# Square sums of seven heads in four column groups, and their inverse roots spread to all partitions through a 4 KB store and a repeated read

## Chip, cores and metric

One core of one Trainium2 chip. The metric is the device time of one execution in microseconds (us). TensorE is PE in the profile, VectorE DVE, ScalarE ACT, GpSimd POOL, SyncE SP; PEld is PE's loading of weights.

## Reference

One decoder layer for a prompt of 1024 tokens and eight single-token samples (T = 1032 columns together), eight heads of 128 value features. The part that matters here is the head-wise normalisation of the attention output and its merging with the pooled branch:

```
def head_rmsnorm(o, g):
    y = o * rsqrt(mean(square(o), axis=-1) + SUBLN_EPS) * g          # mean over the head's 128 features
attn_out = head_rmsnorm(o, subln_g) * (1.0 - lam_init)
g_pool, g_attn = split(sigmoid(gates), 2)
merged = g_pool * pool_out + g_attn * attn_out
x = layer_norm(alpha * x + (1 + g1) * (merged @ w_out))
```

Around it stand the projection of q, k, v, u and the gates, rotary turning of q and k, differential attention, and later a mixture of 16 experts.

## The kernel before

Everything is float32 in value; a product that must be exact to float32 is made of three matmuls over a high and a low half. The attention stage runs over the heads h = 0 to 7, and each head over eight steps i = 0 to 7, one for each block of 128 queries. Every engine has the same order written out by hand: the scores of block i, its maxima (DVE), exponentials (ACT), the combination of the two softmaxes (`combine`, DVE), the turning of the weights by PE into PSUM (`turn`), their split (`weights`, ACT then DVE) and the products with v (`product`, PE).

Between these PE works off the projection of the next head in 15 pieces of 344 columns, two or so in a step, called `filler`. In step 2 these are pieces 4 and 5, the second and third of k. ACT copies each piece out of PSUM (`take`); SP then sends its rows to their rotary partners in four small transfers (`swap`, L700) and after every third piece loads the next weight chunk of 512 KB (L662). DVE turns the pieces (`rope`).

The output O32 of head h - 1 (128 features on the partitions, 1032 tokens along them) is finished in the steps 0 to 2 of head h. ACT squares it into `sqr` in step 2. PE sums the squares over the partitions at the end of step 2 (`squares`, L1178): three matmuls with a 128 x 128 matrix of ones, so every partition holds the same sums. In step 3, behind its exponentials, ACT takes the logarithm of the three pieces and then the exponential of half of it (`inverse_rms`), with a table load before each of the two functions. DVE, at the end of step 3, makes three instructions over 128 x 1032 (`merge`): O32 times the gate (L2284), times `sqr` (L2288), and the sum with the pooled branch (L2290), which SP stores in step 4 (L718). Behind `merge` DVE goes on to step 4: the maxima (L2208), then the low half of the turned weights (L2227), for which PE's product 1 (L946) waits.

SP's other work in steps 3 and 4: `queries_stored` (L722) sends the eight sample queries of the next head to memory, transposed, as 1024 single floats; `queries_everywhere` (L730) waits for that and reads them to all partitions, into the same tile `sqr`. The last head's norm is made behind the loop.

Of the kernel before, what the change touches and what calls it, by code (L numbers as in the profile page):

```python
# [16 lines left out]
P = 128  # L17
# [4 lines left out]
T = SEQ + NS  # L22
# [131 lines left out]
def _build(nc, ctx, I, O):  # L154
# [74 lines left out]
    q_d = dram("q_d", [H, NS * P])  # L229
    x1_d = dram("x1_d", [T, D])  # L230
# [169 lines left out]
    sq_done, ms_ready, ln_done, rst_done = ev("sq_done", 1), ev("ms_ready", 3), ev("ln_done", 3), ev("rst_done", 1)  # L400
# [49 lines left out]
    mb_hi, mb_lo = Again(v_hi.sem, H), Again(qb_landed, 16 * H)  # L450
# [130 lines left out]
    SQBANK = (Sb[1], Sb[3], TB[0])  # L581
# [33 lines left out]
    def _(sp):  # L615
        with nc.allow_non_contiguous_dma(reason="small tables by feature"):
# [107 lines left out]
            def queries_everywhere(h):  # L724
                sp.wait_ge(q_st, 16 * (h + 1))
                if h >= 1:
                    qbc_used.wait(sp, h - 1, 1)
                if h >= 2:
                    merged.wait(sp, h - 2, 0)
                sp.dma_start(sqr[:, 0:1024], q_d[h:h + 1].to_broadcast([P, NS * P])).then_inc(qb_landed, 16)  # L730

# [82 lines left out]
            for h in range(H):  # L814
                for i in range(8):
                    if i == 1:
                        rows_stored(h)
                        if h == H - 1:
                            first_w_out()
                    if i == 3 and h < H - 1:  # L820
                        queries_stored(h + 1)
                    if i == 4 and h:
                        merged_stored(h - 1)
                    if i == 5:
                        if h < H - 1:
                            queries_everywhere(h + 1)
                        if h:
                            sp.wait_ge(mg_st, 16 * h)
                        else:
                            for b in range(2):  # L830
                                sp.wait_ge(pool_st[b], 16 * 4)
                        sp.dma_start(poolc, pool_d[h]).then_inc(poolc_landed, 16)
                        if h == H - 1:
                            first_columns()
                        sT_done.wait(sp, h, 0)
                        pages(h, cv, v_landed)
                    for g in step_pieces(h, i):
                        piece_loads(g)
# [102 lines left out]
    def _(pe):  # L941
# [162 lines left out]
        def scores(h, i):  # L1104
# [8 lines left out]
            if i == 4 and h:  # L1113
                ln_done.wait(pe, h - 1, 1)
# [12 lines left out]
        def turn(h, n):  # L1127
# [4 lines left out]
            if n == 1 and h:  # L1132
                ln_done.wait(pe, h - 1, 2)
# [33 lines left out]
        def squares(h):  # L1167

            sq_done.wait(pe, h, 0)
            if h < H - 1:  # L1170
                kt_copied.wait(pe, h + 1, 4)
                wt_lo.wait(pe, h + 1, 0)
            else:
                wt_lo.wait(pe, h, 9)
                o_copied.wait(pe, h, 3)
                exp_done.wait(pe, h, 7)
            for c in range(3):
                mm((SQBANK if h < H - 1 else SQLAST)[c][:, 0:PIECE], ones, sqr[:, c * PIECE:(c + 1) * PIECE], start=True, stop=True).then_inc(ms_ready.sem, 1)  # L1178

# [63 lines left out]
        for h in range(H):  # L1243
            for i in range(8):
# [38 lines left out]
                if i == 2:  # L1283
                    turn(h, 0)
                    filler()
                    filler()
                    if h:
                        squares(h - 1)
                if i == 3:
# [222 lines left out]
    def _(act):  # L1512
# [81 lines left out]
        def take(g):  # L1594
# [5 lines left out]
            if n == 2 and h:  # L1600
                act.wait_ge(q_st, 16 * h)
# [84 lines left out]
        def inverse_rms(h):  # L1686
            for c in range(3):
                ms_ready.wait(act, h, c)
                act_(sqr[:, c * PIECE:(c + 1) * PIECE], (SQBANK if h < H - 1 else SQLAST)[c][:, 0:PIECE], ACT.Ln, scale=1.0 / P, bias=const("eps")).then_inc(ln_done.sem, 1)
# [71 lines left out]
        for h in range(H):  # L1761
            for i in range(8):
# [26 lines left out]
                if i == 2:  # L1789
# [6 lines left out]
                    operands_v(h)  # L1796
                    filler()
                if i == 3:
                    exps(h, i)
                    if h:  # L1800
                        inverse_rms(h - 1)
# [273 lines left out]
    def _(dve):  # L2075
# [153 lines left out]
        def page_products(h):  # L2229
# [6 lines left out]
            dve.wait_ge(qb_landed, (h + 1) * 16)  # L2236
# [43 lines left out]
        def merge(h):  # L2280
# [6 lines left out]
            rst_done.wait(dve, h, 0)  # L2287
# [495 lines left out]
```

## Time and profile before

| | |
|---|---|
| runs | 1381.63 us median of 3 (1379.3 to 1381.98) |
| profiled execution | 1379.87 us, span 1378.0 us |
| PE busy | 1266.0 us, 92% of the span |
| PEld, DVE, ACT, POOL busy | 80%, 72%, 54%, 9% |
| chain that ended last | PE 69%, DVE 13%, DMA 5%, ACT 5%, SP's queue 4% |
| mean granted PE clock | 0.963 |

The chain is followed back from the last instruction, at each step to what released it. Shares are averages over stages; the change lies in the attention stage, from about 190 to 870 us, where the heads 0 to 6 repeat every 85.41 us.

### The profile page before, as it was taken

How to read it: one execution, taken by the hardware profiler on the slowest of the kernel's cores; microseconds unless marked ns; L12 is line 12 of the kernel's file. 1: busy time of each engine (PE TensorE's matmuls, PEld its weight loads, DVE VectorE, ACT ScalarE, POOL GpSimd, SP SyncE). 2: the span in 40 equal slices, each digit the busy share in tenths (PEclk: the TensorE clock that was granted, in tenths of full speed). 3: DMA queues.
4: the chain of work that ended last, by engine and by line, in shares of the span. 5: the costliest groups of instructions: out<-in, count | busy, mean ns of one | idle time of the engine just before them, and what ended most of it. 6: DMA issues, size and time to landing. Idle time of an engine off the chain costs nothing.

```text
span 1378.0 us, 25385 instructions
## 1 busy us (share of the span) xinstructions
PE 1266.0 (92%) x9166; PEld 1103.1 (80%) x9166; DVE 985.9 (72%) x1492; ACT 738.5 (54%) x1323; POOL 127.8 (9%) x95
## 2 busy tenths in 40 slices
PE   3799989999999999999999978999389999999966
PEld 3688989999999999999999875877278887888832
DVE  2533457577585875858757667799879998999948
ACT  1345333455454554545445554323358898998825
POOL 1533200000000000000000000000011111111042
PEclk9799999999999999999999998999679999999988
DMA  9787456234342343423334344363187989555776
GB/s 325 247 270 259 125 134 109 70 88 120 101 120 67 88 122 98 124 66 98 114 94 128 104 124 125 118 214 145 69 304 267 347 318 368 194 199 178 279 261 200
DMA packets 220326, 233.63 MB, mean 170 GB/s; under 512 B 26390, under 2 KB 193114, under 8 KB 220091
## 3 DMA queue, kind: packets, MB, share of 16 engines
q1 hardware_dynamic: 204971, 177.55, 42.0%
q0 software_dynamic: 6976, 25.23, 5.6%
q10 hardware_dynamic: 8280, 29.51, 5.4%
q8 instruction: 63, 1.03, 0.3%
q14 instruction: 36, 0.29, 0.1%
HBM read 177.20 MB, written 46.82 MB: 163 GB/s over the span
## 4 chain that ended last, share of the span: by engine, by line
PE 69%; DVE 13%; DMA 5%; ACT 5%; SPq 4%; issue 4%; POOL 1%; ACTq 0%; DVEq 0%; POOLq 0%
PE AB L1021 11%; PE AB L1025 10%; PE AB L1022 10%; PE S L946 5%; PE S L948 5%; PE S L947 5%; PE S L1121 4%; ACT F L1520 3%; PE T L1147 2%; DMA F<-in_w_e_up 2%; DMA F<-in_b_ada 2%; ACT R L1520 2%; PE OB L946 2%; PE OB L947 1%; PE OB L948 1%
## 5 line engine op out<-in xcount | busy, mean ns | idle before, releaser
L1520 ACT ACTIVATE R<-F 128x1024 fp32r<-128x1024 f32 (+4 forms) x306 | 292.6, 1003 | 76.0 <-DVE F L2106 41.4
L1021 PE MATMUL AB<-R 128*128 128x344 f32 x960 | 313.1, 330 | 1.2 <-ACT F L1520 1.2
L1022 PE MATMUL AB<-R 128*128 128x344 f32 x960 | 303.9, 320 | 0.0
L946 PE MATMUL S<-R 128*128 128x512 f32 x480 | 192.4, 401 | 1.9 <-ACT F L1520 1.6
L948 PE MATMUL S<-R 128*128 128x512 f32 x480 | 188.1, 392 | 0.0
L947 PE MATMUL S<-R 128*128 128x512 f32 x480 | 187.7, 391 | 0.0
L1021 PEld LDWEIGHTS AB<-R 128*128 128x128 f32 x960 | 181.2, 189 | 3.1 <-issue 3.0
L1022 PEld LDWEIGHTS AB<-R 128*128 128x128 f32 x960 | 181.6, 189 | 0.0
L1025 PE MATMUL AB<-R 128*128 128x344 f32 x960 | 171.6, 321 | 0.0
L1520 ACT ACTIVATE F<-AB 128x344 f32<-128x344 f32 (+3 forms) x129 | 59.0, 459 | 198.9 <-PE AB L1025 183.8
L1025 PEld LDWEIGHTS AB<-R 128*128 128x128 f32 x960 | 155.6, 188 | 0.0
L2721 POOL DMA_INDIRECT F<-h_d,idxs x32 | 49.8, 1557 | 1048.3 <-DVE idxs L2566 817.7
L1520 ACT ACTIVATE F<-S,sm 128x256 f32<-128x256 f32 (+7 forms) x128 | 93.6, 738 | 72.1 <-DVE sm L2208 42.0
L1520 ACT ACTIVATE R<-T 128x512 fp32r<-128x512 f32 (+1 forms) x112 | 63.4, 566 | 111.2 <-PE T L1147 79.9
L946 PEld LDWEIGHTS S<-R 128*128 128x128 f32 x480 | 90.6, 189 | 21.4 <-issue 3.4
L948 PEld LDWEIGHTS S<-R 128*128 128x128 f32 x480 | 90.4, 188 | 19.5
L947 PEld LDWEIGHTS S<-R 128*128 128x128 f32 x480 | 90.7, 189 | 17.7
L2227 DVE TENSOR_TENSOR R<-T,R 128x512 fp32r<-128x512 f32 (+1 forms) x80 | 50.6, 632 | 69.8 <-ACT R L1520 69.8
L2581 DVE TENSOR_TENSOR R<-F,R 128x1024 fp32r<-128x1024 f32 x64 | 78.1, 1221 | 19.4 <-ACT R L1520 19.2
L1520 ACT ACTIVATE F<-S 9x64 f32<-9x64 f32 (+4 forms) x165 | 59.6, 373 | 47.8 <-PE S L1025 24.2
L2583 DVE TENSOR_TENSOR R<-F,R 128x1024 fp32r<-128x1024 f32 x64 | 77.9, 1217 | 0.0
L2604 DVE TENSOR_TENSOR R<-F,R 128x1024 fp32r<-128x1024 f32 x64 | 75.2, 1216 | 1.1 <-ACT R L1520 1.1
(293 smaller groups left out, 2162.5 us busy)
## 6 DMA issues: line engine op xcount, KB each, us to landing
F<-in_w_ada SPq DMA_DIRECT2D x24, 1024.0 KB
F<-in_w_in SPq DMA_DIRECT2D x44, 512.0 KB, 4.5
F<-in_w_e_gate SPq DMA_DIRECT2D x16, 1024.0 KB, 6.2
F<-in_w_e_up SPq DMA_DIRECT2D x16, 1024.0 KB, 11.3
F<-in_w_e_down SPq DMA_DIRECT2D x16, 1024.0 KB, 11.1
y_d<-F ACTq DMA_DIRECT2D x32, 512.0 KB, 7.6
out<-F SPq DMA_DIRECT2D x24, 512.0 KB, 4.1
F<-F SPq DMA_DIRECT2D x192, 43.0 KB, 1.9
```

Of the source, the lines that this page charges most:

```text
L946: mm(out, w[0], m[1], start=start, stop=False)
L947: mm(out, w[1], m[0], start=False, stop=False)
L948: return mm(out, w[0], m[0], start=False, stop=stop)
L1021: mm(bank[:, 0:PIECE], whl[b][0][:, k, :], x[1][:, k, :], start=(k == 0), stop=False)
L1022: mm(bank[:, 0:PIECE], whl[b][0][:, k, :], x[0][:, k, :], start=False, stop=False)
L1025: last = mm(bank[:, 0:PIECE], whl[b][1][:, k, :], x[0][:, k, :], start=False, stop=(k == KC - 1))
L1121: mm(S[:, m * SEQ + a:m * SEQ + a + n], qhl[x][half, i * P:(i + 1) * P], khl[y][half, a:a + n], start=(x == 0 and y == 1), stop=(x == 0 an ...
L1520: return nc.scalar.activation(out, in_, func, **kw)
L2227: TT(wt[n % 2][1][:, cols], TB[0][:, cols], wt[n % 2][0][:, cols].bitcast(F32), ALU.subtract).then_inc(wt_lo.sem, 1)
L2581: TT(gu[b][1][:, k, 0:FF], raw_g[b][:, k, :], gu[b][0][:, k, 0:FF].bitcast(F32), ALU.subtract).then_inc(g_lo, 1)
L2583: TT(gu[b][1][:, k, FF:2 * FF], raw_u[b][:, k, :], gu[b][0][:, k, FF:2 * FF].bitcast(F32), ALU.subtract).then_inc(u_lo, 1)
L2604: TT(dn[b][1][:, c, :], raw_d[b][:, c, :], dn[b][0][:, c, :].bitcast(F32), ALU.subtract).then_inc(dn_lo, 1)
```

## The change

For the seven heads 0 to 6, PE sums the squares with a 128 x 32 matrix of ones in four matmuls of 258 columns. Each writes 32 other partitions of one PSUM bank, so that the quarter q of the tokens stands on the partitions 32q to 32q + 31. The place moves from behind piece 5 to between the pieces 4 and 5. ACT makes one logarithm and one exponential of 128 x 258, moved from step 3 (behind the exponentials) to step 2 (ahead of the taking of piece 5). SP then, in step 3, stores one row of each quarter (4 KB) to memory, waits until that has landed, and reads the 1032 values to all 128 partitions into `sqr`. DVE's `merge` waits for this read instead of ACT. The last head stays as it was.

```diff
-    sq_done, ms_ready, ln_done, rst_done = ev("sq_done", 1), ev("ms_ready", 3), ev("ln_done", 3), ev("rst_done", 1)
+    sq_done, ms_ready, ln_done, rst_done = ev("sq_done", 1), ev("ms_ready", 1), ev("ln_done", 1), ev("rst_done", 1)
...
             def queries_everywhere(h):
-                sp.wait_ge(q_st, 16 * (h + 1))
+                sp.wait_ge(q_st, 16 * max(2 * h, 1))
...
+            def rms_everywhere(h):
+                rst_done.wait(sp, h, 0)
+                sp.dma_start(rms_d[h].rearrange("(q n) -> q n", q=4), sqr[0:P:32, 0:QUARTER]).then_inc(q_st, 16)
+                sp.wait_ge(q_st, 16 * (2 * h + 3))
+                sp.dma_start(sqr, rms_d[h:h + 1].to_broadcast([P, T])).then_inc(qb_landed, 16)
...
+                    if i == 3 and h:
+                        rms_everywhere(h - 1)
                     if i == 3 and h < H - 1:
                         queries_stored(h + 1)
...
             sq_done.wait(pe, h, 0)
             if h < H - 1:
                 kt_copied.wait(pe, h + 1, 4)
-                wt_lo.wait(pe, h + 1, 0)
...
+                for q in range(4):
+                    last = mm(Sb[1][32 * q:32 * q + 32, 0:QUARTER], ones[:, 0:32], sqr[:, q * QUARTER:(q + 1) * QUARTER],
+                              start=True, stop=True, skip_group_check=True)
+                last.then_inc(ms_ready.sem, 1)
+                return
...
                     turn(h, 0)
                     filler()
-                    filler()
                     if h:
                         squares(h - 1)
+                    filler()
...
         def inverse_rms(h):
+            if h < H - 1:
+                ms_ready.wait(act, h, 0)
+                act_(sqr[:, 0:QUARTER], Sb[1][:, 0:QUARTER], ACT.Ln, scale=1.0 / P, bias=const("eps")).then_inc(ln_done.sem, 1)
+                ln_done.wait(act, h, 0)
+                act_(sqr[:, 0:QUARTER], sqr[:, 0:QUARTER], ACT.Exp, scale=-0.5).then_inc(rst_done.sem, 1)
+                return
...
                     operands_v(h)
+                    if h:
+                        inverse_rms(h - 1)
                     filler()
                 if i == 3:
                     exps(h, i)
-                    if h:
-                        inverse_rms(h - 1)
                     filler()
                     filler()
...
-            rst_done.wait(dve, h, 0)
+            if h < H - 1:
+                dve.wait_ge(qb_landed, 16 * (2 * h + 3))
+            else:
+                rst_done.wait(dve, h, 0)
             V(STT(out=O32, in0=sqr, scalar=sublng, in1=O32, op0=ALU.mult, op1=ALU.mult))
```

On PE, in step 2 of head 1, the program of before has the end of piece 5 (L1021 to L1025), the three sums (L1178) and the scores of step 3 (L1121):

```order
949 L1021 MATMUL AB<-R 128x344
950 L1022 MATMUL AB<-R 128x344
951 L1025 MATMUL AB<-R 128x344 x8
952 L1178 MATMUL S<-F,cst 128x344 x2
953 L1178 MATMUL T<-F,cst 128x344
954 L1121 MATMUL S<-R 128x512 x6
```

In the change the four sums (L1182 there) stand between the end of piece 4 and the start of piece 5 (L1030 to L1034 are its lines for the pieces, L1130 for the scores):

```order
933 L1031 MATMUL AB<-R 128x344
934 L1034 MATMUL AB<-R 128x344 x8
935 L1182 MATMUL S<-F,cst 32x258 x4
936 L1030 MATMUL AB<-R 128x344
937 L1031 MATMUL AB<-R 128x344
```

Piece 5 has moved behind the sums, and the scores of step 3 follow piece 5 directly.

On ACT, at the same place in before, the rows 167 to 177 are the taking of piece 4, v's operand, the taking of piece 5, the split of a weight chunk, the exponentials of step 3, the inverse roots with their two table loads, and the taking of the pieces 6 and 7:

```order
167 L1520 ACTIVATE F<-AB 128x344
168 L1520 ACTIVATE R<-F 128x1024
169 L1520 ACTIVATE F<-AB 128x344
170 L1520 ACTIVATE R<-F 128x1024
171 L1520 ACTIVATE F,sm<-S,sm 128x512 x2
172 L1520 ACT_TABLE_LOAD
173 L1520 ACTIVATE F<-S,cst 128x344 x2
174 L1520 ACTIVATE F<-T,cst 128x344
175 L1520 ACT_TABLE_LOAD
176 L1520 ACTIVATE F<-F 128x1032
177 L1520 ACTIVATE F<-AB 128x344 x2
```

In the change:

```order
167 L1532 ACTIVATE F<-AB 128x344
168 L1532 ACTIVATE R<-F 128x1024
169 L1532 ACT_TABLE_LOAD
170 L1532 ACTIVATE F<-S,cst 128x258
171 L1532 ACT_TABLE_LOAD
172 L1532 ACTIVATE F<-F 128x258
173 L1532 ACTIVATE F<-AB 128x344
174 L1532 ACTIVATE R<-F 128x1024
175 L1532 ACTIVATE F,sm<-S,sm 128x512 x2
176 L1532 ACTIVATE F<-AB 128x344 x2
```

Both table loads now stand ahead of the taking of piece 5 (row 173) and of the exponentials of step 3 (row 175).

On SP, in the steps 2 to 5 of head 1 before: twelve transfers of the rotary swap (the last four are piece 5's), a weight chunk, the queries' store, the merged rows' store, a chunk, the queries' read:

```order
212 L700 DMA F<-F 32x344 x12
213 L662 DMA F<-in_w_in 128x8x128
214 L722 DMA q_d<-F 128x8x1
215 L718 DMA mg_d<-F 128x1032
216 L662 DMA F<-in_w_in 128x8x128
217 L730 DMA F<-q_d 128x1024
```

In the change:

```order
212 L701 DMA F<-F 32x344 x12
213 L663 DMA F<-in_w_in 128x8x128
214 L735 DMA rms_d<-F 4x258
215 L737 DMA F<-rms_d 128x1032
216 L723 DMA q_d<-F 128x8x1
217 L719 DMA mg_d<-F 128x1032
```

The new store stands directly behind the weight chunk, and the queries' store directly behind the new read.

## Rows read from the trace of the kernel before

**Rows 1.** Busy time by stretch: the same 30.60 us of heads 1 and 6; head 7
```profile
core 0: us, PE busy (x) PEld busy (x) DVE busy (x) ACT busy (x) POOL busy (x), PEclk, DMA share, GB/s
282.40:313.00 30.60, 30.60 (x205) 28.54 (x205) 24.57 (x43) 17.06 (x32) 0.00 (x0) 1.00 0.29 75
...
709.50:740.10 30.60, 30.60 (x206) 28.53 (x205) 24.50 (x43) 16.83 (x32) 0.00 (x0) 1.00 0.29 75
788.00:814.90 26.90, 22.89 (x155) 20.55 (x153) 16.84 (x27) 14.41 (x29) 0.00 (x0) 1.00 0.43 127
```

**Rows 2.** Timeline of PE, steps 2 to 4 of head 1: start, length, instruction
```profile
296.21 1.32 PE L1178 MATMUL S<-F,cst 128*128 128x344 f32 x4
297.37 0.74 PE L1178 MATMUL T<-F,cst 128*128 128x344 f32 x2
298.04 0.97 PE L1121 MATMUL S<-R 64*128 64x512 f32 x6
...
313.02 0.28 PE L946 MATMUL OB<-R 128*128 128x256 f32 x1
```

**Rows 3.** Timeline of PE, head 0: matmuls in four column groups, then a piece
```profile
257.97 1.06 PE L1204 MATMUL T<-F 128*8 128x128 f32 x32
258.96 0.43 PE L1021 MATMUL AB<-R 128*128 128x344 f32 x1
```

**Rows 4.** Timeline of ACT, steps 2 and 3 of head 1
```profile
292.97 1.05 ACT L1520 ACTIVATE R<-F 128x1024 fp32r<-128x1024 f32 x1
296.41 0.46 ACT L1520 ACTIVATE F<-AB 128x344 f32<-128x344 f32 x1 [2.39 <-PE AB L1025]
...
302.05 1.28 ACT L1520 ACT_TABLE_LOAD   x1
303.34 0.99 ACT L1520 ACTIVATE F<-S,cst 128x344 f32<-128x344 f32 x2
...
306.08 1.07 ACT L1520 ACTIVATE F<-F 128x1032 f32<-128x1032 f32 x1
```

**Rows 5.** Timeline of SP's queue, steps 2 to 4 of head 1
```profile
294.75 4.94 SPq L700 DMA_DIRECT2D F<-F  x8
299.79 0.54 SPq L662 DMA_DIRECT2D F<-in_w_in  x1
300.37 0.58 SPq L722 DMA_DIRECT2D q_d<-F  x1
```

**Rows 6.** DMA issues of the whole run: count, size, median us to landing
```profile
F<-F SPq DMA_DIRECT2D x192, 43.0 KB, 1.9
q_d<-F SPq DMA_DIRECT2D x8, 4.0 KB, 10.7
```

**Rows 7.** Landing of the swap transfer at 287.47, 1.49 us behind a chunk's issue
```profile
DMA to landing us min/median/max: 2.6/2.6/2.6
```

**Rows 8.** Landing of L730's read to all partitions at 192.74, head 0
```profile
DMA to landing us min/median/max: 3.6/3.6/3.6
```

**Rows 9.** Timeline of DVE, steps 3 and 4 of head 1
```profile
307.96 1.29 DVE L2288 SCALAR_TENSOR_TENSOR F<-F,sm 128x1032 f32<-128x1032 f32 x1
309.29 1.23 DVE L2290 TENSOR_TENSOR F<-F 128x1032 f32<-128x1032 f32 x1
310.44 1.49 DVE L2208 TENSOR_REDUCE sm<-S 128x2 f32<-128x1280 f32 x1
311.84 0.68 DVE L2227 TENSOR_TENSOR R<-T,R 128x512 fp32r<-128x512 f32 x1
```

**Rows 10.** Timeline of ACT, step 3 of head 7
```profile
803.58 0.69 ACT L1520 ACTIVATE F<-S,sm 128x512 f32<-128x512 f32 x1 [2.77 <-DVE sm L2206]
```

**Rows 11.** Timeline of DVE, step 3 of head 7
```profile
810.24 1.29 DVE L2288 SCALAR_TENSOR_TENSOR F<-F,sm 128x1032 f32<-128x1032 f32 x1 [2.37 <-ACT F L1520]
```

**Rows 12.** Chunk L662, queries' store behind it: landings, heads 1, 3, 4, 5, 6
```profile
DMA to landing us min/median/max: 4.1/4.1/4.1
DMA to landing us min/median/max: 8.3/8.3/8.3
DMA to landing us min/median/max: 9.0/9.0/9.0
DMA to landing us min/median/max: 6.3/6.3/6.3
DMA to landing us min/median/max: 9.1/9.1/9.1
```

More of the change, by code:

```diff
@@ L229, in _build @@
     q_d = dram("q_d", [H, NS * P])
+    rms_d = dram("rms_d", [H, T])
     x1_d = dram("x1_d", [T, D])
@@ L449, in _build @@
     off3_done, norm3_done = Again(comb.sem, 8 * H), Again(wt_hi.sem, 10 * H)
-    mb_hi, mb_lo = Again(v_hi.sem, H), Again(qb_landed, 16 * H)
+    mb_hi, mb_lo = Again(v_hi.sem, H), Again(qb_landed, 16 * (2 * H - 1))
     wo_hi, wo_lo = sem("wo_hi"), sem("wo_lo")
@@ L579, in late_after @@
         return [EARLY + 2 + n + (n > 5) + (n > 8) + e for e in range(2 if n in (5, 8) else 1)]
-    SQBANK = (Sb[1], Sb[3], TB[0])
+    QUARTER = T // 4
     SQLAST = (Sb[2], OB, TB[0])
@@ L1113, in scores @@
             if i == 4 and h:
-                ln_done.wait(pe, h - 1, 1)
+                ln_done.wait(pe, h - 1, 0)
             L = (i + 1) * P
@@ L1132, in turn @@
             if n == 1 and h:
-                ln_done.wait(pe, h - 1, 2)
+                ln_done.wait(pe, h - 1, 0)
             if n == 0:
@@ L1171, in squares @@
                 kt_copied.wait(pe, h + 1, 4)
-                wt_lo.wait(pe, h + 1, 0)
[L1173 to L1176, printed above, removed]
+                for q in range(4):
[3 more added lines that the diff above has]
+                return
+            wt_lo.wait(pe, h, 9)
+            o_copied.wait(pe, h, 3)
+            exp_done.wait(pe, h, 7)
             for c in range(3):
-                mm((SQBANK if h < H - 1 else SQLAST)[c][:, 0:PIECE], ones, sqr[:, c * PIECE:(c + 1) * PIECE], start=True, stop=True).then_inc(ms_ready.sem, 1)
+                mm(SQLAST[c][:, 0:PIECE], ones, sqr[:, c * PIECE:(c + 1) * PIECE], start=True, stop=True).then_inc(ms_ready.sem, 1)
         def page_rows(h):
@@ L1600, in take @@
             if n == 2 and h:
-                act.wait_ge(q_st, 16 * h)
+                act.wait_ge(q_st, 16 * max(2 * h - 2, 1))
             if n in (3, 6) and h:
@@ L1686, in inverse_rms @@
         def inverse_rms(h):
+            if h < H - 1:
[4 more added lines that the diff above has]
+                return
             for c in range(3):
                 ms_ready.wait(act, h, c)
-                act_(sqr[:, c * PIECE:(c + 1) * PIECE], (SQBANK if h < H - 1 else SQLAST)[c][:, 0:PIECE], ACT.Ln, scale=1.0 / P, bias=const("eps")).then_inc(ln_done.sem, 1)
+                act_(sqr[:, c * PIECE:(c + 1) * PIECE], SQLAST[c][:, 0:PIECE], ACT.Ln, scale=1.0 / P, bias=const("eps")).then_inc(ln_done.sem, 1)
             ln_done.wait(act, h, 2)
@@ L2235, in page_products @@
                 V(nc.vector.memset(os32, 0.0))
-            dve.wait_ge(qb_landed, (h + 1) * 16)
+            dve.wait_ge(qb_landed, 16 * max(2 * h, 1))
             dve.wait_ge(k_landed, (h + 1) * 256)
```

## Prediction

> **What bounds it now.** First the page's busy shares: PE has 92% of the span, no other engine over 80%. Then busy time by stretch, to see whether that holds at the change. In the 30.60 us that run from step 1 to step 4 of a head, PE is busy for 30.60 us in head 1 and in head 6, at full clock [rows 1]; the heads between read the same. In head 7, whose steps hold fewer pieces, PE is busy for 22.89 of 26.90 us. So in heads 1 to 6 a microsecond taken from PE comes off the time, if nothing that PE waits for comes later than PE then does. The timelines of the other engines show how far away such a thing is: PE starts product 1 of head 1 at 313.02 without idle time [rows 2], and DVE has finished its operand at 311.84 + 0.68 = 312.52 [rows 9]. This is 0.50 us of room, of which I give 0.15 to the hand-over between engines (my choice, between 0 and 0.50); 0.35 is left. That operand stands behind `merge` on DVE, and `merge` waits for the inverse roots. The room is the first number to hold against every delay.
>
> **What PE saves.** The three sums run from 296.21 to 298.04, 1.83 us [rows 2]; a float32 matmul is two rows. Four matmuls in four column groups are not in the trace at this size. The nearest row is the samples' product, also in four groups: 32 rows of 128 columns in 0.99 us, the start of the next piece included [rows 3]. That is about 0.03 us for 128 columns, so 8 rows of 258 columns take 8 x 258 / 128 x 0.031 = 0.50 us; with 0.1 us for entering I take 0.6. Below, 0.45 (no entering); above, 1.83, no saving (no overlap: 8 rows, each 258/344 of a sixth of today's 1.83). Saved: 1.83 - 0.6 = 1.23 us a head on PE.
>
> **What ACT does.** It has less to do, and that is worth nothing by itself, as it is 54% busy. What counts is the new place. ACT is free at 292.97 + 1.05 = 294.02 and takes piece 5 at 296.41 [rows 4]. Into this gap go two table loads of 1.28 us [rows 4], a logarithm and an exponential of 258 columns, 0.45 and 0.40 us by scaling (one third of 0.99 and 1.07 us, plus a start): the last ends at 294.02 + 1.28 + 0.45 + 1.28 + 0.40 = 297.4. Piece 5, now behind the sums, is ready at 296.41 + 0.6 = 297.0. So it is taken from 297.4 to 297.9, where it was 296.9. PE does not wait for this: the piece that reuses its bank comes some 5 us later. SP does.
>
> **What SP does.** The last four swap transfers of piece 5 fill half of the 4.94 us up to 299.69, so they begin at about 297.2 [rows 5]. Now they wait until 297.9; the chunk behind them is issued at 300.45 instead of 299.79, and the store of 4 KB at about 301.0. (ACT's result has then been there for 3.6 us. It is SP's order that holds the store, not ACT.) How long the store takes is the disputed price. A small transfer by itself lands after 1.9 us [rows 6]. One that was issued 1.49 us behind a chunk landed after 2.6 us, that is 4.1 us behind the chunk's issue, just when such a chunk lands [rows 7, 12]: it queued behind it. This store is queued 0.55 us behind a chunk, so I take the chunk's landing, 300.45 + 4.1 = 304.6. Bounds: 302.9 (not held by the chunk) and 305.3 (as much longer to memory as the row of 2.6 is longer than 1.9). The read to all partitions is like L730's, 3.6 us with little else in flight [rows 8]: from 304.65 to 308.25. DVE starts L2288 at about 308.35, where it was 307.96 [rows 9].
>
> **What this leaves, without more.** From L2288 the chain on DVE is as before: its operand of product 1 ends 4.56 us later (312.52 - 307.96), at 312.91, and PE can start at 313.06. It did at 313.02. PE's 1.23 us are given back whole as a wait at product 1, and a head is as long as before: +0.04 us, six times +0.2. The exact cover is an accident of two chains, so any further lateness of the read is paid in full: every microsecond is one microsecond of PE, and behind product 1 the scores, maxima and exponentials follow from PE again, so nothing catches up. With the bounds of the store this term lies between -1.2 and +0.8 us a head.
>
> **Head 7.** There ACT idles for 2.77 us ahead of the exponentials of step 3 [rows 10], from 800.8, so the inverse roots are done at 800.8 + 3.4 = 804.2. Store and read of 1.9 and 3.6 us give 809.8, and DVE, which waits until 810.24 for ACT today [rows 11], starts at about 809.9. That is -0.3 us; no queries are stored behind the read in this head. I take 0 with the six small terms above.
>
> **What comes behind the read.** The queries' store of 1024 single floats, which stood behind the chunk, is now issued directly behind the read. It lands after 10.7 us [rows 6], for 4 KB. What it does to the transfer ahead of it can be read from the chunks, the same size as the read: a chunk with this store right behind it landed after 4.1 us in head 1 and 4.2 in head 2, but after 8.3, 9.0, 6.3 and 9.1 us in heads 3 to 6 [rows 12]. Nobody waited for the chunk at once, so this cost nothing. DVE waits for the read at once. Four times of six the lateness was 2.2 to 5.0 us, 4.1 in the mean. The read has larger rows, 8 for each of 16 engines instead of 64, so an engine that is behind has fewer left to do while the floats pass; I take three late heads of six: 3 x 4.1 = 12.3 us. Bounds: none (0) and all six (24.6).
>
> The queries' store moves back by 4.5 us with all this, and the merged rows' store, the queries' read and the pooled rows behind it land 2 to 4 us later. Their first user is some 5 us away today; I cost it at nothing, and at up to 1 us a head if that cover goes.
>
> **Sum.** Against the profiled execution's own 1379.87 us: +0.2 - 0.3 + 12.3, rounded to +12, gives 1392 us. The median of the runs shown is 1.8 us above that execution; I leave the number as it is. About 0.2% (2.8 us) is what a measurement of this kernel can tell from no change.
>
> **The rivals.**
> - *None late.* The read lands after 3.6 us in every head, in spite of the floats behind it. For it: heads 1 and 2 of the chunk. Against it: the other four. Then only the terms near zero are left: 1380, between 1377 and 1383.
>  The Trainium skill, "DMA: Bandwidth & Descriptors", section "Queues, rings and completion order", has a completion count wait for every earlier write of its DMA engine; a later store would then not hold it back, which speaks for this rival. The trace differs for the chunk: four of six landed late with only later writes behind them.
> - *Faster.* Store and read together take less than 5.9 us. DVE then reaches L2288 unhindered at 306.7 (307.96 less the 1.23 us by which PE and all that follows it are earlier), and PE keeps its saving: 6 x 1.23 + 0.7 in head 7 = 8 us, 1372. For it: a swap of 1.9 us and a read of 3.6 make 5.5. Against it: the chunk 0.55 us ahead of the store on the same queue.
>  By the same page, section "Anatomy of one DMA", a transfer costs about 2.0 us and its bytes over 436 GB/s, fitted there for GpSimd's path; store and read would take 5.2 us, and this rival would hold. The rows of 2.6 and 3.6 us lie above this.
> - *No overlap of the column groups.* The sums take 1.83 us; piece 5 is ready at 298.2 and everything on SP's way is 0.8 us later, 6 x 0.8 = 5 us on top of the forecast: 1397. Against it: four groups do overlap in the row of the samples' product.
>
> **Chances.** Some heads late, about 1392, from 1384 to 1404: 0.52. None late: 0.26. Faster: 0.17. No overlap: 0.05. So faster by over 0.2% has 0.17, within 0.2% 0.26, slower 0.57. The range leaves out most of the faster case and the worst of the late ones: 1376 to 1404.
>
> **What the profile after would show.** The sums start right behind piece 4 and take about 0.6 us. ACT ends the small exponential ahead of piece 5. On SP the store lands about when the chunk does, 3.5 us after its issue, and the read 3.6 us after its own, or 6 to 9 in the late heads. DVE is idle ahead of L2288 on account of a DMA, by some 1.6 us or, in late heads, 4 to 7. PE is idle ahead of L946 in step 4, by 1.2 us or 4 to 6. The period of the heads, 85.41 us today, is then uneven: 85.4 in some and 87 to 90 in others. The prediction is wrong if the store slips past the chunk (PE has no idle time at product 1), if the floats do not touch the read (all periods near 85.4), or if the read by itself takes 5 us or more (all heads slower alike).

## The result and the profile after

| | before | after |
|---|---|---|
| median of the runs | 1381.81 us | 1401.85 us (1392.8 to 1404.73) |
| ratio | | 1.0137 [1.0116, 1.0157] |
| profiled execution, span | 1379.87, 1378.0 us | 1404.73, 1402.8 us |
| mean granted PE clock | 0.963 | 0.952 |

The changed kernel is 1.4% slower. (One run of either kernel took over 3000 us: the medians count it, the ratio and the range leave it out, and without it the medians are 1381.63 and 1399.67 us.)

Busy time by stretch comes first again, one row per head from the last product of a head to that of the next, heads 1 to 6. The first number behind the stretch is its length, PEclk the granted clock:

```profile
core 0: us, PE busy (x) PEld busy (x) DVE busy (x) ACT busy (x) POOL busy (x), PEclk, DMA share, GB/s
270.49:355.82 85.33, 83.80 (x615) 77.97 (x614) 59.71 (x103) 41.15 (x89) 0.00 (x0) 1.00 0.42 105
355.82:441.09 85.27, 83.81 (x615) 77.97 (x614) 59.73 (x103) 41.16 (x89) 0.00 (x0) 1.00 0.42 106
441.09:531.59 90.50, 85.37 (x615) 79.54 (x614) 59.71 (x103) 41.17 (x89) 0.00 (x0) 0.98 0.36 101
531.59:620.09 88.50, 85.37 (x614) 79.55 (x614) 59.71 (x103) 41.15 (x89) 0.00 (x0) 0.98 0.40 103
620.09:709.21 89.12, 85.36 (x615) 79.52 (x614) 59.76 (x103) 41.26 (x89) 0.00 (x0) 0.98 0.38 102
709.21:801.06 91.85, 85.63 (x615) 79.79 (x614) 59.76 (x103) 41.26 (x89) 0.00 (x0) 0.96 0.33 93
```

Every head took 85.41 us before. Heads 1 and 2 are 0.1 us shorter now, heads 3 to 6 are 3.1 to 6.4 us longer: +18.1 us over the six. And PE is *busy* 1.6 us longer in the four long heads than in the two short ones, for the same matmuls, at a mean clock below 1. So there are two losses in a long head, a wait and a slower clock.

The waits of PE over the whole run, before and after (us in total, times, longest), say what PE waits for:

```profile
PE OB L946 <- DVE R L2227: 10.2, 10, 2.5
```
```profile
PE OB L955 <- DVE R L2245: 26.9, 17, 5.3
```

L955 is the product's line (L946 before), L2245 the line of DVE that makes its operand. The timelines of head 1 lead there step by step. PE, the four sums behind piece 4 (where three stood behind piece 5 in [rows 2]), then piece 5 and the scores of step 3:

```profile
294.00 0.64 PE L1182 MATMUL S<-F,cst 128*32 128x258 f32 x8
294.57 0.42 PE L1030 MATMUL AB<-R 128*128 128x344 f32 x1
...
298.56 0.96 PE L1130 MATMUL S<-R 64*128 64x512 f32 x6
```

This head lies 1.48 us later in the span than before, so the scores at 298.56 answer to 297.08 in [rows 2], where they stood at 298.04: 0.96 us gained. ACT, the answer to [rows 4]:

```profile
295.53 1.28 ACT L1532 ACT_TABLE_LOAD   x1
296.83 0.48 ACT L1532 ACTIVATE F<-S,cst 128x258 f32<-128x258 f32 x1
297.32 1.28 ACT L1532 ACT_TABLE_LOAD   x1
298.62 0.42 ACT L1532 ACTIVATE F<-F 128x258 f32<-128x258 f32 x1
298.94 0.44 ACT L1532 ACTIVATE F<-AB 128x344 f32<-128x344 f32 x1
```

SP's queue, the answer to [rows 5]:

```profile
301.91 0.53 SPq L663 DMA_DIRECT2D F<-in_w_in  x1
302.49 0.56 SPq L735 DMA_DIRECT2D rms_d<-F  x1
305.83 0.35 SPq L737 DMA_DIRECT2D F<-rms_d  x1
306.22 0.43 SPq L723 DMA_DIRECT2D q_d<-F  x1
312.24 0.34 SPq L719 DMA_DIRECT2D mg_d<-F  x1
```

The store is issued 0.58 us behind the chunk, and the read that waits for it 3.34 us later. The read's landings, heads 1 to 6 (line L737, one row per head):

```profile
DMA to landing us min/median/max: 3.7/3.7/3.7
DMA to landing us min/median/max: 3.6/3.6/3.6
DMA to landing us min/median/max: 6.7/6.7/6.7
DMA to landing us min/median/max: 4.6/4.6/4.6
DMA to landing us min/median/max: 6.1/6.1/6.1
DMA to landing us min/median/max: 7.7/7.7/7.7
```

Late are heads 3, 4, 5 and 6, the very heads in which the chunk was late in [rows 12]. DVE's `merge` in head 1 and in head 3, with the idle time ahead of it (answer to [rows 9]):

```profile
309.65 1.29 DVE L2309 SCALAR_TENSOR_TENSOR F<-F,sm 128x1032 f32<-128x1032 f32 x1 [1.19 <-DMA F<-rms_d]
...
483.84 1.29 DVE L2309 SCALAR_TENSOR_TENSOR F<-F,sm 128x1032 f32<-128x1032 f32 x1 [4.79 <-DMA F<-rms_d]
```

And product 1 of head 3, and the granted clock of the stretch that begins just behind it:

```profile
488.55 0.42 PE L955 MATMUL OB<-R 128*128 128x256 f32 x1 [4.25 <-DVE R L2245]
```
```profile
488.70:492.10 3.40, 3.40 (x15) 3.40 (x16) 2.46 (x6) 2.50 (x6) 0.00 (x0) 0.50 0.83 206
492.20:531.50 39.30, 39.30 (x304) 36.41 (x303) 27.09 (x47) 17.73 (x40) 0.00 (x0) 1.00 0.35 102
```

PE waits 4.25 us for the operand and then runs at half its clock (1.2 GHz) for 3.4 us. The waits of the six heads are 0.65, 0.58, 4.25, 2.25, 2.88 and 5.33 us; a half-clock stretch goes with each of the four long ones (6.8 us in head 6, where it begins within the wait) and with neither of the short ones. Before, the clock was full from 206 to 824 us.

One more look at head 3: the bytes that all transfers moved from 476 to 487 us, in 40 slices of 0.275 us.

```profile
GB/s 229 84 11 0 0 0 0 135 90 315 435 345 315 154 111 33 2 0 0 0 0 0 0 0 0 0 0 0 0 0 0 0 0 0 0 0 0 0 0 0
```

Read and floats were issued at 477.01 and 477.41. Traffic is over by 480.7, and the read counts as landed at 483.75. It is the count that comes late, not the bytes.

### The profile page after: what moved, and what is told of

It is laid out like the page before. It is cut to its first block, busy times and chain, and to the rows that moved or that the text cites. A ratio compares the mean times of both kernels' runs of the same rounds, so it can differ in the third digit from the quotient of the medians.

```text
span 1402.8 us, 25413 instructions
## 1 busy us (share of the span) xinstructions
PE 1275.2 (91%) x9180; PEld 1108.0 (79%) x9180; DVE 986.5 (70%) x1492; ACT 728.2 (52%) x1309; POOL 128.6 (9%) x95
## 2 busy tenths in 40 slices
DMA packets 221389, 237.35 MB, mean 169 GB/s; under 512 B 26530, under 2 KB 193282, under 8 KB 221155
## 4 chain that ended last, share of the span: by engine, by line
PE 60%; DVE 13%; DMA 9%; SPq 5%; ACT 5%; issue 4%; POOL 2%; ACTq 0%; DVEq 0%; POOLq 0%
PE AB L1030 8%; PE AB L1031 8%; PE AB L1034 8%; PE S L955 6%; PE S L957 6%; PE S L956 6%; PE S L1130 3%; DMA F<-rms_d 3%; ACT F L1532 2%; PE T L1156 2%; DMA F<-in_b_ada 2%; ACT R L1532 2%; PE OB L955 2%; DMA rms_d<-F 2%; PE OB L956 1%
## 5 line engine op out<-in xcount | busy, mean ns | idle before, releaser
L1030 PE MATMUL AB<-R 128*128 128x344 f32 x960 | 318.1, 335 | 1.2 <-ACT F L1532 1.2
L1031 PE MATMUL AB<-R 128*128 128x344 f32 x960 | 307.5, 324 | 0.0
L955 PE MATMUL S<-R 128*128 128x512 f32 x480 | 192.4, 401 | 1.9 <-ACT F L1532 1.6
L1030 PEld LDWEIGHTS AB<-R 128*128 128x128 f32 x960 | 184.9, 193 | 5.6 <-issue 3.0
L1031 PEld LDWEIGHTS AB<-R 128*128 128x128 f32 x960 | 184.9, 193 | 0.0
L1034 PE MATMUL AB<-R 128*128 128x344 f32 x960 | 171.6, 320 | 0.0
L1034 PEld LDWEIGHTS AB<-R 128*128 128x128 f32 x960 | 155.6, 188 | 0.0
L955 PEld LDWEIGHTS S<-R 128*128 128x128 f32 x480 | 90.5, 189 | 21.2 <-issue 3.1
L956 PEld LDWEIGHTS S<-R 128*128 128x128 f32 x480 | 90.7, 189 | 17.5
L2245 DVE TENSOR_TENSOR R<-T,R 128x512 fp32r<-128x512 f32 (+1 forms) x80 | 50.6, 633 | 69.2 <-ACT R L1532 69.2
L2602 DVE TENSOR_TENSOR R<-F,R 128x1024 fp32r<-128x1024 f32 x64 | 78.2, 1222 | 19.1 <-ACT R L1532 18.8
L2604 DVE TENSOR_TENSOR R<-F,R 128x1024 fp32r<-128x1024 f32 x64 | 78.0, 1219 | 0.0
L2226 DVE TENSOR_REDUCE sm<-S 128x2 f32<-128x1280 f32 (+3 forms) x32 | 60.3, 1885 | 24.2 <-PE S L1133 24.2
```

The source lines that it names most:

```text
L955: mm(out, w[0], m[1], start=start, stop=False)
L956: mm(out, w[1], m[0], start=False, stop=False)
L1030: mm(bank[:, 0:PIECE], whl[b][0][:, k, :], x[1][:, k, :], start=(k == 0), stop=False)
L1031: mm(bank[:, 0:PIECE], whl[b][0][:, k, :], x[0][:, k, :], start=False, stop=False)
L1034: last = mm(bank[:, 0:PIECE], whl[b][1][:, k, :], x[0][:, k, :], start=False, stop=(k == KC - 1))
L2226: nc.vector.tensor_reduce(nmax, S[:, :].rearrange("p (m n) -> p m n", m=2)[:, :, 0:L], AX.X, ALU.max, negate=True).then_inc(smax.sem, 1)
```

## The experiments

All ratios are to the kernel before, run on the same chip beside it (1380.8 to 1381.7 us).

**Hold the floats back until the read has landed.**

```diff
             def queries_stored(h):
                 piece_rope.wait(sp, h, 2)
+                if h >= 2:
+                    sp.wait_ge(qb_landed, 16 * (2 * (h - 2) + 3))
```

> The changed kernel, but SP waits until the read to all partitions has landed before it issues the queries' store of 1024 single floats. If the floats make the read late (theory): every read in heads 1 to 6 lands in 3.5 to 3.8 us, PE's idle time ahead of product 1 is 0.6 to 0.7 us in all six heads, no head lasts longer than 85.5 us, and the kernel stands within 0.2% of the kernel before. If the reads are late for another reason (the chunk ahead, other traffic of the heads 3 to 6): reads of 4.5 to 8 us stay in three or four heads, and the kernel stays slower by about 1.3%.

1383.98 us, ratio 1.002 [1.0009, 1.003]. The seven reads:

```profile
DMA to landing us min/median/max: 3.3/3.6/3.8
```

None is late, PE's waits at product 1 are at most 1.16 us, and no head has a half-clock stretch. By the ratios, 16 of the 19 us are gone: without the floats behind the read, no read is late. Two heads do last longer than the 85.5 us that I expected (85.89 and 86.40), those with the longest waits at product 1 (0.85 and 1.16 us).

**Store, read and floats right behind piece 5's swaps, the chunk behind them.**

Store and read are the two halves of `rms_everywhere`; what stands in the first bracket is issued ahead of the swaps, in the second between the swaps and the chunk.

```diff
...
-                    for g in step_pieces(h, i):
-                        piece_loads(g)
+                    for n, g in enumerate(step_pieces(h, i)):
+                        if i == 2 and n == 1 and h:
+                            piece_loads(g, (), (lambda: rms_stored(h - 1), lambda: rms_read(h - 1), lambda: queries_stored(h + 1)))
+                        else:
+                            piece_loads(g)
```

> The changed kernel with the weight chunk moved behind: SP has, behind piece 5's swap, the store of 4 KB, the read, the queries' floats directly behind it, and then the chunk. If the chunk holds the store (theory): the store lands 1.9 to 2.1 us after its issue instead of 3.3, and the read is issued some 1.4 us earlier. If the floats make the read late (theory): some of the six reads still land after 4.5 to 8 us, PE still idles by 1 to 4 us in those heads, and the kernel is slower by 0.2 to 0.9%. If the chunk was the cause of the lateness (rival): all reads land in 3.5 to 3.8 us, PE does not idle ahead of product 1, and the kernel is faster by 0.3%.

1385.12 us, ratio 1.0028 [1.0014, 1.0042]. The read is issued 1.65 us behind the store in every head: without the chunk ahead, that is the store's own time, so in the changed kernel the chunk did hold it. The reads:

```profile
DMA to landing us min/median/max: 3.4/3.8/4.0
```

None is late although the floats follow each by 0.4 us. Here floats behind the read are not enough to delay it. A new wait takes the place: the chunk, now behind the floats, comes late to ACT in step 4 of each head, and PE idles 0.4 to 1.9 us at product 2 and 0.4 behind it. Head 1:

```profile
315.84 1.06 ACT L1542 ACTIVATE R<-F 128x1024 fp32r<-128x1024 f32 x1 [2.38 <-DMA F<-in_w_in]
```

**Store ahead of the swaps, read ahead of the chunk, floats behind the chunk.**

```diff
...
-                    for g in step_pieces(h, i):
-                        piece_loads(g)
+                    for n, g in enumerate(step_pieces(h, i)):
+                        if i == 2 and n == 1 and h:
+                            piece_loads(g, (lambda: rms_stored(h - 1),), (lambda: rms_read(h - 1),))
+                        else:
+                            piece_loads(g)
```

> The changed kernel with the store ahead of piece 5's swap and the read between that swap and the chunk; the floats stay behind the chunk, as in the kernel before. If the two queueings (store behind chunk, floats behind read) are the whole loss (theory): the read lands in under 4 us and before DVE wants it, PE has no idle time ahead of product 1, a head lasts 84.6 to 84.8 us, and the kernel is 4 to 6 us faster than the kernel before (0.3 to 0.4%). If store and read cost too much in any place (rival): DVE still idles ahead of its second merging instruction and the kernel is not faster than before.

1378.56 us, ratio 0.998 [0.9964, 0.9996]. The reads take 4.2 to 5.2 us, with chunk and floats behind them, but come before DVE wants them; PE does not idle at product 1. Four periods are 84.46 to 84.48 us, 0.95 below before. Heads 3 and 4 have 85.66 and 85.64, since now the chunk ahead of the floats lands 13 us after its issue there and ACT waits for it (head 3):

```profile
483.35 1.06 ACT L1542 ACTIVATE R<-F 128x1024 fp32r<-128x1024 f32 x1 [2.42 <-DMA F<-in_w_in]
```

**Only the move: sums and inverse roots earlier, three full sums as before, no store and no read.**

```diff
                     turn(h, 0)
                     filler()
-                    filler()
                     if h:
                         squares(h - 1)
+                    filler()
...
                     operands_v(h)
+                    if h:
+                        inverse_rms(h - 1)
                     filler()
                 if i == 3:
                     exps(h, i)
-                    if h:
-                        inverse_rms(h - 1)
```

> The kernel before with the square sums and the inverse roots only moved to their earlier places: the old three matmuls with 128 x 128 ones, three logarithms and one exponential of 1032 columns, no store and no read. Theory: PE keeps its 1.83 us of sums, ACT takes piece 5 about 2.2 us later, DVE finds the inverse roots ready, and the kernel stands within 0.2% of before. Rival, that the move itself costs or gains: a difference of 0.3% or more, with idle time of PE behind piece 5.

1381.7 us, ratio 1.0004 [0.9992, 1.0015], all periods 85.4 us. The earlier place is worth nothing by itself, and its table loads cost nothing.

**Make `merge` late without any transfer:** one operation of DVE that changes no value ahead of it in the kernel before, and in a second kernel three (`range(3)`).

```diff
+            if h < H - 2:
+                for _ in range(1):
+                    V(TT(O32, O32, O32, ALU.max))
             rst_done.wait(dve, h, 0)
```

> The kernel before, with one added VectorE operation over a head's 128x1032 tile (an elementwise maximum of the tile with itself, about 1.27 us by the like group, no other value changes) right ahead of the merge of heads 0 to 5. No store, no read: the merge is late for a reason that has nothing to do with transfers. My account: VectorE has about 0.35 us of room there before product 1 of the next head waits, so TensorE waits about 0.9 us in each of six heads, and a wait this short does not take the clock down (in the changed kernel the waits of 0.6 us did not, those of 2.25 us and more did): +5.5 us, about 1386.5. Rival A, any wait at this place costs the clock too (about 1.6 us each): +15 us, about 1396. Rival B, the room is larger than I read: no change, 1381.

> The same as the run with one added VectorE operation, with three of them: the merge is 3.8 us later in six heads, about the mean lateness of the four late heads of the changed kernel, without any transfer. My account: TensorE waits 3.45 us in each of six heads and runs at half clock for about 3.4 us after each, which costs 1.6 us more: 6 x 5.05 = +30 us, about 1411. Rival, the half clock in the changed kernel came of something else there (the transfers, not the wait): 6 x 3.45 = +21 us, about 1402, and the granted clock shows no half stretch behind the six waits.

With one, 1387.0 us, ratio 1.0041 [1.0026, 1.0056]: PE waits 0.76 us in each head, at full clock (first row of the kernel with one; two rows of the kernel with three):

```profile
270.43:356.85 86.42, 84.78 (x613) 78.92 (x613) 60.93 (x103) 42.75 (x90) 0.00 (x0) 1.00 0.34 98
```
```profile
271.71:362.21 90.50, 86.31 (x612) 80.43 (x613) 63.40 (x105) 42.79 (x90) 0.00 (x0) 0.98 0.33 94
362.21:451.15 88.94, 84.76 (x612) 78.89 (x613) 63.39 (x105) 42.70 (x90) 0.00 (x0) 1.00 0.34 95
```

With three, 1412.56 us, ratio 1.0226 [1.0212, 1.0239]. PE waits 3.3 us in every head. Five heads have the half-clock stretch and last 90.3 to 90.7 us; head 2 has none and lasts 88.94. So the clock's price is 1.4 to 1.75 us, and it comes of a wait alone, no transfer being needed. The three operations put the merge 3.80 us later on DVE, so the room ahead of product 1 is 3.80 - 3.30 = 0.50 us, all that [rows 2, 9] show; the 0.15 us that I took off for the hand-over was too much.

**Floats held back until the chunk has landed,** on the order store, swaps, read, chunk.

```diff
                     if i == 3 and h < H - 1:
+                        if h:
+                            c = step_pieces(h, 2)[1] // 3 + 3
+                            sp.wait_ge(w_landed[c % 2], raw_landed(c))
                         queries_stored(h + 1)
```

> The variant with the 4 KB store ahead of piece 5's swaps and the read between those swaps and the weight chunk, and now the queries' floats held back until that chunk has landed. If the 1.2 us that heads 3 and 4 lost in that variant came of the chunk landing 13 us late among the floats, the chunk now lands within 6 us of its issue in all six heads, no ScalarE wait on it is left, all six periods are 84.5 us, and the time falls by 2 to 2.5 us against that variant: about 1376, 0.4% below before. Rival: the queue that now waits for the chunk issues the queries' later transfers and the merge's store later, and ScalarE or VectorE waits there instead: 1378 to 1381. A second rival, the chunk is late for another reason (its own issue behind the read): still 8 us and more, and the same loss in heads 3 and 4.

1373.6 us, ratio 0.9955 [0.9941, 0.997]: the fastest of all, 0.45% below before. The chunk lands in 5.4 to 6.0 us in all six heads, and the periods of the heads 2 to 4, as an example, are

```profile
352.57:437.05 84.48, 83.60 (x614) 78.05 (x615) 59.68 (x102) 41.04 (x88) 0.00 (x0) 1.00 0.46 107
437.05:521.51 84.46, 83.58 (x614) 78.00 (x615) 59.70 (x102) 41.04 (x88) 0.00 (x0) 1.00 0.46 106
521.51:606.14 84.63, 83.73 (x615) 78.06 (x615) 59.79 (x102) 41.16 (x88) 0.00 (x0) 1.00 0.47 108
```

That is the gain that the four sums hold once no transfer is late. The six heads give 4.8 us of it; the rest of the 7 us lies in the start and the end of the span, which vary by some us from run to run.

**Chunk only when the read has landed:** neither ahead of the read nor right behind the floats.

```diff
-                            piece_loads(g, (), (lambda: rms_stored(h - 1), lambda: rms_read(h - 1), lambda: queries_stored(h + 1)))
+                            piece_loads(g, (), (lambda: rms_stored(h - 1), lambda: rms_read(h - 1), lambda: queries_stored(h + 1),
+                                                lambda: sp.wait_ge(qb_landed, 16 * (2 * h + 1))))
```

> The variant with store, read and floats right behind piece 5's swaps, and the weight chunk now issued only when the read has landed, so that the chunk stands neither ahead of the read nor right behind the floats. In that variant the reads landed in 3.4 to 4.0 us with the floats right behind them; in the changed kernel, with the chunk ahead of the store and nothing behind the floats for 6 us, four of six landed late. If the chunk ahead is what made the read sensitive to the floats, all six reads land within 4.0 us here again. If it was the chunk behind the floats that kept the reads on time there, reads land late here (4.5 to 8 us in some heads) as in the changed kernel. For the time: the chunk lands among the floats and later than in that variant, so ScalarE waits for it in step 4 for 1 to 3 us more in each head: 1386 to 1400; slower than that variant in either case.

1395.31 us, ratio 1.0098 [1.0081, 1.0115], from ACT waiting for the chunk as expected. Reads:

```profile
DMA to landing us min/median/max: 3.3/3.7/4.4
```

Six of six within 4.4 us, again with the floats right behind. So it was not the chunk behind the floats that kept them on time. That leaves the chunk ahead as what makes a read sensitive, with one reserve: here and in the second experiment the read also stands 2 to 3 us earlier in the head than in the changed kernel.

**The store held until the chunk has landed,** everything else as in the changed kernel; and **the changed kernel a second time.**

```diff
                     if i == 3 and h:
+                        if h < H - 1:
+                            c = step_pieces(h, 2)[1] // 3 + 3
+                            sp.wait_ge(w_landed[c % 2], raw_landed(c))
                         rms_everywhere(h - 1)
```

> The changed kernel, with the 4 KB store of heads 1 to 6 held until the weight chunk ahead of it has landed; read and queries' floats follow as before. In the variants without the chunk ahead, twelve reads landed in 3.3 to 4.4 us with the floats right behind them; in the changed kernel, where the store is issued 0.6 us behind the chunk and both land together, four of six landed late. If it is the store in flight together with the chunk that makes the read late, the store now lands 1.7 us after its issue and all six reads in 3.4 to 4.4 us: the read comes about 1.7 us later than in the changed kernel's two clean heads, TensorE waits about 2.3 us in each of six heads, and with 1.6 us of half clock behind most of these waits the time is about 1398 to 1400. Rival: a chunk just ahead in the queue is enough, in flight or not; then some reads land in 4.5 to 8 us as in the changed kernel, and the time is 1405 to 1415.

> The changed kernel unaltered, a second profiled execution. If the late landings belong to the order in the queue, again some three to five of the six reads land in 4.5 us or more, each such head with a TensorE wait of 2 us and more at product 1 and a half-clock stretch behind it, and the two clean heads may be other ones. If the late landings were a matter of that one execution, all six land in about 3.7 us and the span is near 1378.

The first: 1416.44 us, ratio 1.0261 [1.0238, 1.0285]. Its seven reads:

```profile
DMA to landing us min/median/max: 3.4/6.4/8.3
```

My theory, store and chunk in flight together, falls: the read follows the store by 1.65 us, and still heads 3 to 6 land in 6.7, 6.4, 7.9 and 8.3 us, heads 1 and 2 in 3.4 and 3.8. The rival holds: a chunk just ahead in the queue goes with late reads, in flight or not. The second: 1400.59 us, and once more heads 3 to 6 (5.3, 8.0, 7.7, 9.8) and not heads 1 and 2 (3.4, 3.3). Its last four periods:

```profile
437.16:526.46 89.30, 85.34 (x614) 79.53 (x615) 59.69 (x102) 41.11 (x88) 0.00 (x0) 0.98 0.38 101
526.46:618.83 92.37, 85.66 (x615) 79.83 (x615) 59.72 (x102) 41.22 (x88) 0.00 (x0) 0.96 0.34 98
618.83:710.43 91.60, 86.11 (x614) 80.27 (x615) 59.72 (x102) 41.21 (x88) 0.00 (x0) 0.96 0.35 99
710.43:803.68 93.25, 85.20 (x614) 79.37 (x615) 59.73 (x102) 41.21 (x88) 0.00 (x0) 0.96 0.32 92
```

With [rows 12] that makes four executions in which the same four heads are late, so it is no chance of a run. But the head alone does not fix it. In the run with three operations the chunk ahead of the floats lands on time in head 3 (first row), and in the order store, swaps, read, chunk it lands late in head 2 as well (second row):

```profile
DMA to landing us min/median/max: 4.3/4.3/4.3
```
```profile
DMA to landing us min/median/max: 8.9/8.9/8.9
```

What decides which heads are late I could not settle.

**Runs of eight floats in place of single ones.** The queries are stored as they stand in a partition, and the two products read them with a stride of eight; on the changed kernel, and on the order store, swaps, read, chunk.

```diff
-                sp.dma_start(q_d[h].rearrange("(b f) -> f b", b=NS), q32[:, SEQ:T]).then_inc(q_st, 16)
+                sp.dma_start(q_d[h].rearrange("(f b) -> f b", b=NS), q32[:, SEQ:T]).then_inc(q_st, 16)
...
-    qb = sqr[:, 0:1024].rearrange("p (b f) -> p b f", b=8)
+    qb = sqr[:, 0:1024].rearrange("p (f b) -> p b f", b=8)
```

> The changed kernel with one edit to the queries' store: its 1024 values are stored in the order in which they stand in a partition (128 runs of eight floats in place of 1024 single floats), and the products read them with a stride of eight. Order of the queue, store, read and chunk stay. If the late reads come of the single floats' long drain (what was issued behind them landed 12 to 14 us after their issue, while their packets moved within 1.5 us), the queries' store now lands in about 2 us, all six reads land within 4 us, the merge's store lands about 3.2 us behind its issue, no half clock is left in heads 1 to 6, and the six periods are about 85.3 us: about 1380 to 1382. If the strided read makes the two products of a head slower (they take 1.22 us each now), VectorE has them off the path in this stretch and nothing more is lost. Rival: it is the place in the queue and not the single floats; then reads still land in 4.5 to 8 us in heads 3 to 6 and the time stays near 1400.

> The same edit to the queries' store on the variant with the 4 KB store ahead of piece 5's swaps and the read between those swaps and the chunk, without any added wait. If the single floats alone made the chunk late in heads 3 to 5 there, all six periods are 84.5 us, as in the variant that held the floats back: 1372 to 1376, 0.35 to 0.6% below before. Rival: the strided products or the chunk behind the read cost something new: 1377 to 1381.

The transfers did what was expected. On the changed kernel the reads land in

```profile
DMA to landing us min/median/max: 3.5/3.7/3.9
```

with chunk ahead and the queries' store behind as before; the merged rows' store lands in 3.2 us in place of up to 8.3, and in the other order the chunk lands within 6.0 us in all heads. So the single floats, 1024 of them, are the cause, and not the place alone. The Trainium skill, "DMA: Bandwidth & Descriptors", section "Rules for kernel authors", says that a last dimension that is not contiguous becomes one descriptor per element and should be rearranged; the trace agrees, with 7168 packets under 512 B fewer (19362 against 26530), which is 896 for each of eight stores.

The times did not: 1403.22 us, ratio 1.0164 [1.0143, 1.0184], and 1394.25 us, 1.0091 [1.0072, 1.0109]. I had let DVE hide the strided products, and that step was wrong. The 16 products, first row, took 1.22 us each before; PE waits for DVE in step 1 of every head (second row):

```profile
L2259 DVE TENSOR_TENSOR F<-F x16: 2064/2204/2258, 195.7 to 812.2; 128x1024 f32<-128x1024 f32 x16
```
```profile
289.90 0.39 PE L955 MATMUL OB<-R 128*128 128x256 f32 x1 [1.73 <-DVE R L2245]
```

Two products of 0.98 us more make DVE 2 us later and PE wait 1.73 us, and the clock falls behind most of these waits. A read with a stride of 32 bytes is what the Trainium skill, "SBUF — State Buffer", section "Door 1: The DMA port swizzle (why `[64,N]` ≈ `[32,N]`)", counts as leaving a 16-byte line at each access, with a penalty. The factor here is 1.8; no run shows that the line is the cause of it. Putting the eight floats back in order elsewhere was not tried.

## Why the prediction was right, and where it was not

The direction and the main mechanism held: the read lands late behind the floats in some heads, PE waits at product 1, and the periods become uneven. The forecast was 1392 us, the result 1401.85, within the range and 10 us above; two executions, 1404.03 and 1404.73, lie just outside it. Taken by its steps:

| step of the prediction | forecast | measured |
|---|---|---|
| PE's saving at the sums | 1.23 us (0 to 1.38) | 0.96 at the scores, 0.95 in a clean period |
| ACT takes piece 5, behind the small exponential | 297.4 | 297.46 (298.94 less the shift of 1.48) |
| store behind chunk; read behind store | 0.55; 3.6 us | 0.58; 3.2 to 4.0, held by the chunk |
| read without disturbance | 3.6 us | 3.6, 3.7 |
| clean heads | +0.04 us | -0.08, -0.14 |
| room ahead of product 1 | 0.35 us | 0.50 us |
| PE's wait in a clean head | 1.2 us | 0.65, 0.58 |
| late heads, lateness | 3 of 6, 4.1 us each | 4 of 6, waits 1.6 to 4.7 us above the clean ones |
| half clock behind a late head | not in the sum | about 1.6 us each, 6.5 us in all |
| head 7, to its product 1 | -0.3 us | -0.4 us |

**The term that was too small** is the price of a late read, "every microsecond is one microsecond of PE". The waits beyond those of a clean head sum to 3.63 + 1.63 + 2.26 + 4.71 = 12.2 us, against the forecast's 12.3; that agreement is luck, four heads of 3.1 where I had three of 4.1. On top of it the clock took 6.5 us: 18.1 - 12.2 us of wait + 0.6 us gained by the six clean parts. The two runs with added operations show the price apart from any transfer, and the order store, swaps, read, chunk with runs of eight floats shows it once more: of its heads with equal waits of 1.73 us, those without a half-clock stretch last 86.44 us and those with one 87.98. Its heads 1 and 2:

```profile
269.65:356.09 86.44, 83.83 (x615) 78.01 (x615) 61.68 (x102) 41.16 (x88) 0.00 (x0) 1.00 0.36 104
356.09:444.07 87.98, 85.37 (x615) 79.55 (x615) 61.68 (x102) 41.14 (x88) 0.00 (x0) 0.98 0.36 103
```

**The count of late heads** was in [rows 12] and I argued it down from four to three by the size of the read's rows. In the changed order that failed: the same four heads are late for the read as for the chunk.

**The mechanism, "floats directly behind",** was half of it for the read. With no chunk ahead, twelve reads with the floats right behind them landed within 4.4 us, and with runs of eight floats six reads with both neighbours landed within 3.9. So the read was late only with both: a chunk ahead, in flight or not, and single floats behind. For the chunk itself this does not hold. In the kernel before, and in the three kernels that keep its order (only the move, one operation, three operations), the chunk has only the small swaps ahead of it, and 15 of 24 landed in 6.3 us or more. A large transfer ahead is thus no general condition, and no run shows why reads behind the swaps were spared and chunks were not (the read's larger rows, as I argued, or another thing). That a count waits for earlier writes, which I put to the rival *none late*, does not by itself explain these rows: what came late were counts with only the floats issued after them. How the floats hold a count back, and why heads 1 and 2 of the changed kernel escape, stays open.

**The saving of the sums** was 1.23 us on paper and 0.95 in the clean periods. The four matmuls do overlap (8 rows in 0.57 us until the next piece starts); piece 5's second row then starts 0.26 us behind its first, where the later ones follow by 0.16, and the rest of the difference I cannot place.

**The rivals.** *None late* is out in the changed kernel, but it is what the run with held floats gives: 1383.98, not faster than before, as the sum without the late term said. *Faster* failed on the chunk ahead of the store, and on the late reads; without that chunk store and read took 5.0 to 5.6 us in the second experiment, below the 5.9 that it asked for. With the store ahead of the swaps it came true by 0.95 us a head instead of 1.23. *No overlap* is out by the sums' 0.64 us.

The rest of the profiled execution's +24.8 us need not come of the change: +1.5 us in head 0 (a longer half-clock stretch at 202 us) and +5.6 us behind head 7's product 1. The second execution of the same kernel has neither, and its span is 1398.7 us.

## What to carry over

A transfer that an engine waits for at once should not stand directly ahead of one of many single elements, least of all with a large transfer ahead of it; price it by the worst neighbours that the trace of before shows, and do not argue them down. Price a long wait on PE as the wait plus the slow clock behind it. The same four sums made this kernel 1.4% slower or 0.5% faster by the order of four transfers on one queue and one wait.

## What the runs showed of the hardware

- Behind a store of 1024 single floats traffic is over within 3.3 us of its issue (head 3 above), but what is issued behind it, and sometimes what stands just ahead of it, counts as landed only 12 to 14 us after that issue (the merged rows' store in head 1: floats 306.22, landing 320.59; the chunk ahead of the floats in head 3 of the third experiment: floats 470.18, landing 483.32).
- In heads 1 to 6 of all runs PE's granted clock did not fall with waits for DVE of up to 1.4 us, fell with 11 of the 17 of 1.7 to 2.0 us and with 22 of the 23 longer ones (the one is head 2 of the run with three operations, 3.29 us). It fell to 1.2 GHz, for 3.4 us in most rows, at a price of 1.4 to 1.8 us. In head 7 it also fell behind a wait of 1.5 us in two runs (the third experiment and the one with one operation).
- A 4 KB store lands 1.65 us after its issue where no large transfer is in flight (second experiment) and together with a 512 KB chunk that is 0.6 us ahead of it.
- An fp32 product of 128x1024 whose one operand is read with a stride of eight elements takes 2.20 us on DVE, against 1.22 us.
